# Order of norm sums, 1/rms, norms and pooling windows in the prefix and the first mixer tile of a hybrid decoder layer

### Which function is being tuned?

```python
h = rmsnorm(x, norm_mix_g[l]);  z = h @ w_in[l]
q_pre, f_pre, i_pre, g_pre, p = split(z)
f = lb + (1 - lb) * sigmoid(f_pre);  log_f = log(f);  k = 1 - f;  q = silu(q_pre)
# chunkwise scan per head: b = cumsum(log_f)
state = exp(b_last) * state + (k * exp(b_last - b))^T v
o     = intra-chunk scores with decay @ v  +  (q * exp(b)) @ state
o_a = rmsnorm_head(o) * gain * silu(g_pre)
o_b = (trailing mean of p over 2, 4, 8, 16 tokens - p) @ w_pool * pool_scale
x = x + concat(o_a, o_b) @ w_out
x = x + cross_attention(rmsnorm(x), rmsnorm(mem))      # 4 heads, 256 memory tokens
x = x + square(relu(rmsnorm(x) @ w_ff1)) @ w_ff2
return rmsnorm(x) * final_norm_g
```

### Which lines change?

In the prefix, TensorE sums the squares of P2 between the matmul groups of the value projection of P0, and those of P3 right behind the forget projection of P2; before, they were spread over the value projections of P1 and P2. ScalarE computes 1/rms of the next tile ahead of the first pair of logs. VectorE does the first half of the next norm ahead of the first pair of scans, and the second half ahead of its copies of values and the second pair of scans. In the first mixer tile GpSimd does pooling windows 0, 1 and 2, then the next norm's squares 2 to 7, then window 3; the other tiles keep their order.

```diff
--- before.py
+++ after.py
@@ -434,12 +434,14 @@
             f_chunks(1)
             for n in range(4):
                 v_proj(0, n, "P")
+                sums("P2", 2 * n)
+                sums("P2", 2 * n + 1)
             for i in range(3):
                 pe.wait_ge(cb_in[i], 16)
             for T in range(1, 4):
                 if T == 2:
                     f_chunks(2)
-                    for kc in range(4):
+                    for kc in range(8):
                         sums("P3", kc)
                 elif T == 3:
                     need_hT("P3")
@@ -453,12 +455,6 @@
                     if n == 1:
                         kd_T(T - 1, 1, "P")
                         prefix_states(T - 1, 0)
-                    if T == 1 and n in (0, 1):
-                        for kc in range(4 * n, 4 * n + 4):
-                            sums("P2", kc)
-                    if T == 2 and n < 2:
-                        sums("P3", 4 + 2 * n)
-                        sums("P3", 5 + 2 * n)
                     if n == 2:
                         prefix_states(T - 1, 1)
             w = in_w(IN_P)
@@ -914,10 +910,10 @@
                 if T == 1:
                     copy_v(0, 0)
                     copy_v(0, 2)
+                if T < 3:
+                    rs(f"P{T + 1}")
                 ln_f(T, 0)
                 kdT_copy(T - 1, 0)
-                if T < 3:
-                    rs(f"P{T + 1}")
                 kdT_copy(T - 1, 1)
                 ln_f(T, 1)
                 copy_v(T, 0)
@@ -1286,12 +1282,12 @@
             copy_v(0, 3)
 
             for T in (1, 2):
+                norm_prefix(T + 1, range(4))
                 scans_prefix(T, 0)
-                norm_prefix(T + 1, range(4))
+                norm_prefix(T + 1, range(4, 8))
                 copy_v(T, 1)
+                scans_prefix(T, 1)
                 copy_v(T, 3)
-                norm_prefix(T + 1, range(4, 8))
-                scans_prefix(T, 1)
                 steps(T - 1)
                 kd_prefix(T, 0)
                 kd_prefix(T, 1)
@@ -1847,11 +1843,16 @@
                     wait_full(("VO", 7, 1))
                     for half in range(2):
                         p.dma_start(out=wreg[:, OUT0 + half], in_=w_out_d[half]).then_inc(wo_in[half], 16)
-                windows(i, (0,))
-                next_squares((2, 3))
-                windows(i, (1,))
-                next_squares(range(4, 8))
-                windows(i, (2, 3))
+                if i == 0:
+                    windows(0, (0, 1, 2))
+                    next_squares(range(2, 8))
+                    windows(0, (3,))
+                else:
+                    windows(i, (0,))
+                    next_squares((2, 3))
+                    windows(i, (1,))
+                    next_squares(range(4, 8))
+                    windows(i, (2, 3))
                 kd_of(i, 0)
                 decayed_q(i, 0)
             wait_full(("v", 7, 3))
```

### What did one profiled run look like?

The page is one execution under the profiler, slowest core; times in us unless marked ns, Lnnn a source line. Parts: engine busy times, 40 slices in busy tenths (PEclk is TensorE's granted clock), DMA queues, the critical chain, the costliest instruction groups (busy, mean ns, idle before and its releaser), DMA issues.

```text
span 1070.4 us, 17597 instructions; the slowest of 8 cores (1059.2 to 1070.4 us)
## 1 busy us (share of the span) xinstructions
PE 965.4 (90%) x4837; PEld 457.2 (43%) x4837; DVE 446.9 (42%) x720; ACT 388.9 (36%) x748; POOL 455.2 (43%) x462
## 2 busy tenths in 40 slices
PE   3787786879989899589999999999999999999995
PEld 1233452344444354344444444444444444444443
DVE  3656536433654836765444322312121212222345
ACT  2555434435536345374575212111111111111342
POOL 1635125618267275548861365333333332323210
PEclk9898898989989999689999999999999999999998
DMA  8998840164030022205003550006100300000124
GB/s 197 238 211 168 140 80 0 37 210 80 20 139 1 1 81 79 40 2 150 9 2 58 102 117 2 1 1 119 40 1 5 75 1 1 1 1 1 79 80 158
DMA packets 17318, 72.94 MB, mean 68 GB/s; under 512 B 2640, under 2 KB 4816, under 8 KB 13136
## 3 DMA queue, kind: packets, MB, share of 16 engines
q0 software_dynamic: 5184, 32.70, 17.1%
q1 hardware_dynamic: 12048, 39.13, 11.2%
HBM read 89.85 MB, written 14.68 MB: 98 GB/s over the span
## 4 chain that ended last, share of the span: by engine, by line
PE 80%; DVE 7%; issue 5%; ACT 4%; DMA 3%; POOL 1%; DVEq 0%; ACTq 0%; SPq 0%; POOLq 0%
PE psum L367 31%; PE psum L753 19%; PE psum L690 5%; PE psum L708 5%; PE psum L382 3%; PE psum L610 3%; PE psum L356 2%; PE psum L532 2%; PE psum L805 2%; PE psum L483 2%; DVE sb_scr L1218 1%; PE psum L421 1%; DMA sb_wreg<-w_in 1%; DVE sb_scr L1249 1%; DVE sb_scr L1396 1%
## 5 line engine op out<-in xcount | busy, mean ns | idle before, releaser
L367 PE MATMUL psum<-sb_scr,sb_wreg 128*128 128x512 bf16 x1264 | 299.4, 391 | 14.6 <-DVE sb_scr L1218 4.0
L1386 DVE TENSOR_TENSOR sb_xt<-sb_xt,psum 128x512 f32<-128x512 f32 x184 | 124.1, 685 | 315.8 <-PE psum L753 284.3
L1885 POOL TENSOR_TENSOR sb_scr<-sb_scr 128x512 bf16<-128x512 f32 x128 | 132.5, 1040 | 254.7 <-ACT sb_scr L1172 254.7
L1172 ACT ACTIVATE sb_scr<-psum 128x512 f32<-128x512 f32 x128 | 76.4, 597 | 348.5 <-PE psum L367 327.3
L367 PEld LDWEIGHTS psum<-sb_scr,sb_wreg 128*128 128x128 bf16 x1264 | 125.2, 100 | 171.7 <-issue 35.3
L753 PE MATMUL psum<-sb_scr,sb_wreg 128*128 128x512 bf16 x736 | 162.6, 379 | 0.2
L1680 POOL TENSOR_TENSOR sb_scr<-sb_xt 128x512 bf16<-128x512 f32 (+1 forms) x84 | 88.9, 1080 | 74.7 <-PE psum L356 64.5
L1218 DVE SCALAR_TENSOR_TENSOR sb_scr<-sb_xt,sb_gains,psum 128x512 bf16<-128x512 f32 x128 | 86.9, 742 | 65.9 <-ACT psum L844 65.9
L753 PEld LDWEIGHTS psum<-sb_scr,sb_wreg 128*128 128x128 bf16 x736 | 72.0, 98 | 87.3 <-issue 1.6
L356 PE MATMUL psum<-sb_scr,sb_ones 128*128 128x512 bf16 (+1 forms) x120 | 42.2, 409 | 27.6 <-POOL sb_scr L1680 12.1
L690 PE MATMUL psum<-sb_wreg,sb_scr 128*128 128x512 bf16 x256 | 60.1, 387 | 6.7 <-DVE sb_scr L1218 6.3
(11 more groups left out here) (155 smaller groups left out, 1120.9 us busy)
## 6 DMA issues: line engine op xcount, KB each, us to landing
sb_wreg<-w_ff POOLq DMA_DIRECT2D x12, 1024.0 KB, 12.0
sb_xt<-xp SPq DMA_DIRECT2D x16, 512.0 KB, 8.8
sb_xt<-x SPq DMA_DIRECT2D x16, 512.0 KB, 10.8
y<-sb_xt SPq DMA_DIRECT2D x16, 512.0 KB, 3.0
sb_scr<-w_ff POOLq DMA_DIRECT2D x4, 1024.0 KB, 17.8
sb_wreg<-w_in POOLq DMA_DIRECT2D x3, 1024.0 KB, 28.4
sb_wreg<-w_in POOLq DMA_DIRECT2D x4, 512.0 KB, 9.4
sb_wreg<-w_xk POOLq DMA_DIRECT2D x2, 1024.0 KB, 19.2
```

Of the source, the lines that this page charges most:

```text
L367: ins = pe.matmul(bank[b], w[:, kc, c0:c0 + 128], src[:, kc, :], start=(kc == 0), stop=(kc == 7))
L1172: a.activation(out=rtmp[i % 3], in_=bank[b], func=AF.Relu).then_inc(s_relu, 1)
L1386: v.tensor_tensor(x[:, dc, :], x[:, dc, :], bank[b], ALU.add).then_inc(s_res, 1)
L1885: p.tensor_tensor(uT[c % 2][:, fc, :], r, r, ALU.mult).then_inc(s_u, 1)
```

### How long did it take before?

| what | value |
|---|---|
| time, median of 3 runs | 1065.95 us (1062.96 to 1066.38) |
| the profiled execution | 1071.96 us |
| its span on the slowest core (core 5) | 1070.4 us |
| spans of all cores | 1059.2 to 1070.4 us |
| TensorE matmul busy | 965.4 us, 90% |
| VectorE, ScalarE, GpSimd busy | 446.9, 388.9, 455.2 us |
| granted TensorE clock, mean, core 5 | 0.954 |

### What was predicted before the run?

TensorE was taken to wait for an engine chain in the prefix and GpSimd's squares in the first mixer tile. Gains of 8 to 9, less about 1, and 6.5 made 14 us, 13 kept: 1053 us, range 1046 to 1061.

### Faster or slower?

Run time went down by 1.0%.

The change makes the kernel faster: 1055.42 us (median of 4 runs, 1054.87 to 1056.82) against 1066.16 us before (4 runs beside it). The ratio is 0.9899, with a 95% interval of [0.9883, 0.9915]: 10.7 us less, where 13 us were forecast.

What follows compares the result with a forecast made beforehand.

Steps and rivals of the forecast that it cites:

- Prefix: Prefix: earlier sums, 1/rms and norm let TensorE's projections start sooner; 8 to 9 us, less about 1 for busy DMA.
- the third forget projection of tile P2: Prefix, tile 2: 1/rms at about 57.6, norm ending near 67; projection gains 2.7 us, about 1.5 more from the clock.
- P3's first projection: Prefix, tile 3: norm ahead of the scan ends at 88; projection starts at 89 to 90 instead of 97.86 us.
- busy DMA: Prefix: DMA is busy all through it, which takes about 1 us off the 8 to 9 us gain.
- steps of one chain: Prefix: TensorE waits for last sum of squares, 1/rms on ScalarE, norm and scans on VectorE, then the next projection.
- Pooling order: First mixer tile: two windows fit GpSimd's 14.05 us idle time, so TensorE's 7.30 us wait goes; gain 6.5 us.
- the 2.5 us: First mixer tile: deduction for short waits for single squares and for a bank ScalarE frees after 1/rms; some 2.5 us.
- The strongest way to the other side: Delayed logs and scans, and windows running when squares are wanted, become equally long new waits: 1070 us; chance of slower 0.03.

### Why was the prediction nearly right, and where it was too high?

**The main cause.** In the prefix the next tile's norm now finishes 4 us earlier for P2 and 8 to 9 us earlier for P3, and TensorE's projections follow at once (P2's third without a wait, P3's first after 0.43 us). The last projection of the prefix starts at 108.0 instead of 117.1 us (medians over the cores), and with the prefix part alone the kernel took 1058.2 us against 1065.8 us: 7.6 us of the 10.4 us that the whole change brought beside it (10.7 us in its first timing; an earlier timing of the prefix part, of two executions on another chip, gave 10.4 us).

**Prefix: right, in size and in mechanism.** The prediction said that the third forget projection of tile P2 would gain 2.7 us, and 1.5 us more from the clock, and that P3's first projection would start at 89 to 90 us. They started at 72.33 us (75.12 before) and at 89.23 us (97.86), and P2's 16 matmuls took 3.61 us instead of 5.23 us. It gave the prefix 8 to 9 us, less about 1 for busy DMA; measured were 9.1 us at the end of the prefix with the whole change, 9.9 us with the prefix part alone, and of those 7.6 us in the time.

**The gain needs both halves of the reordering.** The prediction added them as steps of one chain, and that is what they are. With sums and 1/rms early but VectorE's scans still ahead of the norm, the prefix ended at 117.2 us, no earlier than before, and the kernel took 1062.7 us against 1065.2 us: VectorE idled 3.08 us for logs that 1/rms had pushed back. With VectorE's new order alone it ended at 117.0 us, and the kernel took 1063.95 us against 1065.84 us, with an interval of the ratio that reaches over 1: VectorE idled 7.19 us for a late 1/rms, with the scans held up behind it. Only together does the norm fill the time in which VectorE would wait for logs. In the time, unlike at the end of the prefix, neither half is shown to be worth nothing: the 2 us or so that either kernel may have gained come behind the prefix, and their cause wasn't traced.

**Pooling order: right mechanism, mis-sized term.** The prediction said that the wait of 7.3 us for a square goes with 1.7 us of half-speed matmuls, less 2.5 us for short waits: 6.5 us. The wait went, on every core. But the order alone was worth 2 us (1063.4 against 1065.2 us), and 2.8 us on top of the prefix (1055.4 against 1058.2 us). The term that failed is the 2.5 us. TensorE got to the third gate head sooner, and its bank is freed by the silu of the first query head, which ScalarE does behind the second pair's exponentials and 1/rms. That cost 3.4 to 3.5 us on every core, and on six of the eight the 16 matmuls behind took 6.3 us instead of 3.6 us, 2.7 us more (5.1 us on one core, 3.6 us on another): the clock penalty was not removed but moved. So 6.2 us stand on most cores where the prediction had 2.5 us. Of its 9.0 us that leaves 2.8 us; the stretch from the first query head to the next tile's pooling projection became 2.7 us shorter (29.05 against 26.4 us). With the silus of two heads put into ScalarE's idle time ahead of the exponentials the kernel took 1050.8 us, 4.7 us under the whole change.

**Why the silu was so late.** Partly ScalarE's order, partly VectorE. Its second extract of decays (core 6) ended 12.7 us after the first query head's start, where it ended 9.4 us after it before, since GpSimd was now at work during the small operations of both extracts, and some of them took 1.0 to 1.2 us instead of 0.16 us. About half of the 3.3 us came in the first extract, beside the windows, and half in the second, beside the squares. With three of the four windows cut to 64 columns the wait fell to 2.4 us on every core and the kernel took 1050.1 us. The stretch from the first query head to the next tile's pooling projection (core 6) became 2.6 us shorter (23.7 against 26.4 us): 1.1 us of wait and 1.0 us of slow matmuls (5.30 us for 16 instead of 6.28 us). So the windows make about a third of the wait, and ScalarE's order and the squares the rest. What that kernel gained beyond these 2.6 us, of about 4 in all, wasn't taken apart.

**The strongest way to the other side** was that delayed logs, scans and windows turn into new waits as long as the old ones. In the prefix that happened with either half of the reordering alone, not with both; in the mixer tile it happened for 6.2 us (3.5 of wait and 2.7 of clock) out of some 9 us.

**What is given back behind stays open.** In the profiled executions 12.2 us were gained at the start of the fold and 10.2 us at the last matmul (medians over the cores). TensorE's waits in the last three mixer tiles, from the first scores to the first attention scores, don't explain the 2 us between them: they sum to 24.6 us after and 24.1 us before (means over the cores), and the wait for the norm ahead of the attention is the same, 6.3 us on most cores and 6.7 us on the others in either kernel. A second profiled execution of the kernel after had its last matmul 12.6 us ahead of the kernel before, so 2 us are within what single executions differ by.

### What carries over to other kernels?

Moving an operation ahead in one engine's in-order list pays only when its inputs are early too and the engine that uses its result takes it at once: judge the parts of a reordering together, since here neither half alone moved the end of the prefix and both together moved it by 9 us. When an idle engine is given work between two waits, ask which engine then works at the same time, and which bank or buffer TensorE meets next once the first wait is gone. A wait and the slow clock behind it can move together to the next link of the chain.

### What did the runs show of the hardware?

Small operations of VectorE can take many times their length beside a GpSimd operation on SBUF: a copy of 128x8 f32 took 1.24 us, ending with GpSimd's operation of 1.27 us, and 0.16 us alone; two scans took 3.97 us beside the squares and 2.34 us alone. It goes the other way too: right behind that copy, GpSimd's copy of 128x16 f32 took 1.27 us beside an operation of VectorE with two inputs in SBUF (1.21 us), and 0.19 us alone. The Trainium skill, SBUF — State Buffer, section "SBUF: two separate sides", says that VectorE, with two inputs in SBUF or in a two-port mode (which an f32 copy within SBUF takes), and GpSimd share a pair of ports which one of them holds for a whole instruction while the other is blocked. The copy's 1.24 us beside the 1.27 us agrees.

A change of function table on ScalarE cost 1.3 us and no more when ScalarE was otherwise running, by this trace of the kernel with the silus ahead (core 6):

```profile
163.97 1.28 ACT L1015 ACT_TABLE_LOAD   x1
...
165.27 1.09 ACT L1015 ACTIVATE sb_scr<-psum 128x512 f32<-128x512 f32 x2
```

The activation starts 0.02 us behind the load. The activation before the load ended at 163.95. The Trainium skill, ScalarE: Activation LUTs, section "What ACT_TABLE_LOAD costs", gives 1.28 us for the load, which agrees, and a drain of 1.38 us on top, which does not show here.

The granted clock doesn't follow from the length of the last wait alone. It was still 1.00 behind waits of 1.0 to 1.2 us between matmuls of the query heads. With three of the first tile's pooling windows cut to 64 columns, 16 matmuls behind a wait of 2.36 us took 5.30 us instead of 3.6 us on all eight cores. With two silus put ahead of the exponentials, 24 matmuls behind 2.90 us (core 6) took 6.63 us, where they took 5.34 us behind 0.95 us in the kernel after. Behind 3.52 us on core 6 of the kernel after 16 took 6.28 us, with a granted clock of 0.50 in the first 3 us. But on core 0 of the same execution the clock stayed at 1.00 through a wait of 3.36 us, and in the second profiled execution of the kernel after, core 1, through 3.52 us:

```profile
170.36 3.61 PE L367 MATMUL psum<-sb_scr,sb_wreg 128*128 128x512 bf16 x16
177.50 3.61 PE L367 MATMUL psum<-sb_scr,sb_wreg 128*128 128x512 bf16 x16 [3.52 <-ACT sb_scr L1015]
```

So the price of such a wait, here 0 to 2.7 us on top of its length, is read over all cores and not from one.
